# The fifth row tile of an output projection moves across a barrier in a hybrid attention block

**Profiler page.** The page is one execution under the profiler, slowest core; times in us unless marked ns, Lnnn a source line. Parts: engine busy times, 40 slices in busy tenths (PEclk is TensorE's granted clock), DMA queues, the critical chain, the costliest instruction groups (busy, mean ns, idle before and its releaser), DMA issues. The chain is left out here.

```text
span 2165.3 us, 30816 instructions
## 1 busy us (share of the span) xinstructions
PE 2108.8 (97%) x9992; PEld 1741.3 (80%) x9992; DVE 1430.8 (66%) x2103; ACT 1036.5 (48%) x1863; POOL 1091.3 (50%) x892
## 2 busy tenths in 40 slices
PE   8999999899999999989999989999999999999999
PEld 6899999777777777768888878888888888888887
DVE  5788888977655656578676797666634644354463
ACT  6566666567767666644333443333323223222221
POOL 2566665635465766468556666566346710020220
PEclk9999999999999999999999999999999999999999
DMA  7133243687676666665444654444678762233363
GB/s 249 39 111 94 83 121 113 212 250 243 189 212 192 196 188 209 233 197 185 160 140 146 235 191 152 141 145 165 214 242 279 238 206 104 98 136 133 134 221 115
DMA packets 293440, 374.20 MB, mean 173 GB/s; under 512 B 27150, under 2 KB 187118, under 8 KB 291519
## 3 DMA queue, kind: packets, MB, share of 16 engines
q1 hardware_dynamic: 293310, 372.56, 53.3%
HBM read 247.28 MB, written 125.19 MB: 172 GB/s over the span
## 5 line engine op out<-in xcount | busy, mean ns | idle before, releaser
L128 PE MATMUL bank<-f_t_hi,f_w_hi 128*128 128x512 f32 x896 | 350.1, 391 | 14.5 <-DVE f_w_lo L1888 7.5
L128 PE MATMUL bank<-f_t_hi,f_w_lo 128*128 128x512 f32 x896 | 349.1, 390 | 0.0
L128 PE MATMUL bank<-f_t_lo,f_w_hi 128*128 128x512 f32 x896 | 349.1, 390 | 0.0
L128 PE MATMUL bank<-f_w_hi,f_a_hi 128*128 128x512 f32 x896 | 348.5, 389 | 0.0
L128 PE MATMUL bank<-f_w_lo,f_a_hi 128*128 128x512 f32 x896 | 348.5, 389 | 0.0
L128 PE MATMUL bank<-f_w_hi,f_a_lo 128*128 128x512 f32 x896 | 348.5, 389 | 0.0
L2727 POOL TENSOR_TENSOR a_p_lo<-a_prob,a_p_hi 128x512 fp32r<-128x512 f32 (+1 forms) x192 | 233.9, 1229 | 175.5 <-DVE a_p_hi L2872 65.6
L128 PEld LDWEIGHTS bank<-f_t_hi,f_w_hi 128*128 128x128 f32 x896 | 168.5, 188 | 52.8 <-issue 16.5
L2039 POOL TENSOR_TENSOR f_r<-f_r,f_y 128x512 f32<-128x512 f32 x24 | 42.1, 1787 | 325.3 <-DMA f_r<-s_x 325.3
L2140 DVE TENSOR_TENSOR f_a_lo<-f_a_raw,f_a_hi 128x1024 fp32r<-128x1024 f32 x112 | 157.5, 1406 | 73.4 <-ACT f_a_hi L2064 73.2
L128 PEld LDWEIGHTS bank<-f_t_hi,f_w_lo 128*128 128x128 f32 x896 | 168.5, 188 | 35.2
(11 more groups left out here) (340 smaller groups left out, 4832.7 us busy)
## 6 DMA issues: line engine op xcount, KB each, us to landing
f_a_raw<-s_aop SPq DMA_DIRECT2D x112, 512.0 KB, 4.4
w_raw<-in_w_ff SPq DMA_DIRECT2D x64, 512.0 KB, 5.3
s_aop<-f_a SPq DMA_DIRECT2D x128, 256.0 KB, 4.4
s_aop<-f_s SPq DMA_DIRECT2D x96, 256.0 KB, 2.4
f_w_raw<-in_w_ff SPq DMA_DIRECT2D x64, 256.0 KB, 5.7
f_t_raw<-s_hop SPq DMA_DIRECT2D x14, 1024.0 KB, 8.3
f_r<-in_w_ff SPq DMA_DIRECT2D x48, 256.0 KB, 6.2
a_vals<-s_v SPq DMA_DIRECT2D x40, 264.0 KB, 4.8
```

The source lines that it names most:

```text
L128: ins = pe.matmul(out, a, b, start=(first and j == 0), stop=(last and j == n - 1))
```

**Timings so far.**

| | us |
|---|---|
| median of 3 runs | 2167.49 (2166.9 to 2167.51) |
| span of the profiled execution, first to last instruction | 2165.3 |

**Reference program.**

```python
h = rms_norm(x, g_attn)
proj = h @ w_in                          # one projection for three groups of heads
out_a = sliding-window attention, 8 heads of 64     # from proj alone
out_b = chunk-causal latent attention, 4 heads      # softmax over all earlier keys
out_m = attention to a fixed memory of 256, 4 heads
mixed = concat([out_a, out_b, out_m])    # 512 + 256 + 256
x = x + mixed @ w_o                      # the output projection
hf = rms_norm(x, g_ffn)
x = x + square(relu(hf @ w_ff1)) @ w_ff2
```

**Change tried.** Tile 4 is loaded and split in the drain, as a fifth early tile: SP loads its `out_a` into `e_swa` behind the first store of rows, ACT rounds it into a new tile `e_next_hi`, DVE subtracts into `e_next_lo`, which lies where the first tile's rows were (so DVE waits for that tile's store, which has its own semaphore now). Behind the barrier it is visit 0 as before, but it needs no load and no split there. Its eight portions stand in slots -6 to -2, between the chunks of the first two heads, and its second half uses the bank of the later row spreads instead of `pY`, so that the halves need not wait for each other. Its two additions stand in slot 0. The three visits that are left in the first group (tiles 5 to 7) are spread over slots 0 to 21, four slots to a half: visit 1's portions move from slots 6 to 10 to slots 0 to 5, its load from slot -3 to slot -9, and its split on ACT from slot 3 to slot -3. From slot 24 on the table is the same.

```diff
+    next_hi, next_lo = at("next_hi", [P, HP, P], m_at + 8 * KB, F32R), at("next_lo", [P, HP, P], x_at, F32R)
...
-        sp.dma_start(S["x_local"][v * P:(v + 1) * P, :], x2[v][:, :]).then_inc(stored, 16)
+        sp.dma_start(S["x_local"][v * P:(v + 1) * P, :], x2[v][:, :]).then_inc(first_stored if v == 0 else stored, 16)
...
+    def split_next_hi(ac):
+        ac.wait_ge(swa_loaded[NE % 2], 16 * (NE // 2 + 1))
+        ac.activation(next_hi[:, :, :], swa[NE % 2][:, :, :], ACT.Copy).then_inc(next_hi_done, 1)
+
+    def split_next_lo(dve):
+        dve.wait_ge(next_hi_done, 1)
+        dve.wait_ge(first_stored, 16)
+        dve.tensor_tensor(next_lo[:, :, :], swa[NE % 2][:, :, :], next_hi[:, :, :].bitcast(F32), ALU.subtract)
...
     def all_stored(eng):
-        eng.wait_ge(stored, 16 * NE)
+        eng.wait_ge(first_stored, 16)
+        eng.wait_ge(stored, 16 * (NE - 1))
...
                     E["store"](sp, 0)
+                    E["load_swa"](sp, NE)
                     first_loads(sp, R, S, (3, 4))
...
                     E["split_m_hi"](ac, 3)
+                    E["split_next_hi"](ac)
                     exponent(tc)
...
                     latent_low(tb, 1, pD, l_hi, l_lo)
+                    E["split_next_lo"](dve)
                     rotate_latents(tc)
...
-    RAMP = -6
-    visits, portion_slot = [], []
-    LOCAL_OF = (range(NE, 8), range(8, 11), range(11, 13), range(13, NT), ())
+    visits, portion_slot = [(NE, 0)], [-6, -6, -5, -5, -4, -4, -3, -2]
+    LOCAL_OF = (range(NE + 1, 8), range(8, 11), range(11, 13), range(13, NT), ())
...
-        if part == 0:
+        if part == 0 and v:
             put("swa_load", max(first - 9, split_slot[LOCAL[t - NE - 2]] + 1 if t >= NE + 2 else -1000), v)
...
-        put("added", half + later, (v, 0))
-        put("added", last + later, (v, 1))
+        put("added", half + later if v else 0, (v, 0))
+        put("added", last + later if v else 0, (v, 1))
...
         if v < NV - QT:
-            return pY
+            return banks[6] if (v, a) == (0, 1) else pY
...
+                if U == 0:
+                    ac.wait_ge(y_made, 2)
...
-                b, part = m_of(v), visits[v][1]
+                part = visits[v][1]
+                mh, ml = (m_hi[m_of(v)], m_lo[m_of(v)]) if v else (E["next_hi"], E["next_lo"])
...
-                if k == 0 or k == 1 and v in EARLY:
+                if v and (k == 0 or k == 1 and v in EARLY):
                     pe.wait_ge(m_lo_done, split_count(v, k))
```

More of the change, by code:

```diff
@@ L256, in early_visits @@
     x_loaded, stored = [sem(f"x_loaded{v}") for v in range(NE)], ctx.enter_context(nc.semaphore("e_stored"))
+    first_stored, next_hi_done = ctx.enter_context(nc.semaphore("e_first_stored")), sem("next_hi_done")
     def m_split_wait(eng, v):
@@ L342, in early_visits @@
                 first_highs=first_highs, first_lows=first_lows,
+                next_hi=next_hi, next_lo=next_lo, split_next_hi=split_next_hi, split_next_lo=split_next_lo,
                 all_stored=all_stored, store_last=store_last, sems=sems, end=m_at)
@@ L2402, in attend_and_project @@
             continue
-        lo, n = first_slot[u] if u else RAMP, 2 * (len(local) + len(other))
+        lo, n = first_slot[u], 2 * (len(local) + len(other))
         hi = first_slot[u + 1]
@@ L2430, in split_count @@
         if v in EARLY:
-            return v + 1 if k in early(v) else v + 1 + len(EARLY)
-        return v + 1 + (len(EARLY) if v > EARLY[-1] else 0)
+            return v if k in early(v) else v + len(EARLY)
+        return v + (len(EARLY) if v > EARLY[-1] else 0)
     tail = portion_slot[(NV - QT) * 2 * KH]
@@ L2447, in attend_and_project @@
             put("m_split", N + LAG - 1, (v, early(v)))
-        put("m_split", N + LAG + 1 if v in EARLY else tail + 8 if v == NV - 1 else first - 3, (v, tuple(k for k in range(KH) if k not in early(v))))
+        if v:
+            put("m_split", N + LAG + 1 if v in EARLY else tail + 8 if v == NV - 1 else first - 3, (v, tuple(k for k in range(KH) if k not in early(v))))
         later = 1 if v < NV - QT else 0
-        put("added", half + later, (v, 0))
-        put("added", last + later, (v, 1))
+        put("added", half + later if v else 0, (v, 0))
+        put("added", last + later if v else 0, (v, 1))
         last += later
@@ L2648, in sync @@
                 sp.wait_ge(R["front_mo_stored"][t % 2], 16 * (t // 2 + 1))
-                if t >= NE + 2:
-                    sp.wait_ge(m_lo_done, LOCAL[t - NE - 2] + 1)
+                if t > NE + 2:
+                    sp.wait_ge(m_lo_done, LOCAL[t - NE - 2])
                 sp.dma_start(swa[t % 2][:, :, :], S["mix"][:, :, t * P:(t + 1) * P]).then_inc(swa_loaded[t % 2], 16)
@@ L2797, in scalar @@
                 u, g, r = units[U]["u"], U // 4, U % 4
+                if U == 0:
+                    ac.wait_ge(y_made, 2)
                 if u >= 2:
-                    ac.wait_ge(m_lo_done, visit_of[QT * (u - 1) - 1, 1] + 1)
+                    ac.wait_ge(m_lo_done, visit_of[QT * (u - 1) - 1, 1])
                 ac.activation(mixed[u % 2][half * VD:(half + 1) * VD, tile, :], pO[U % 2][0:VD, :], ACT.Copy)
@@ L2811, in scalar @@
                     if v == EARLY[-1]:
-                        ac.wait_ge(m_lo_done, LOCAL[-1] + 1)
+                        ac.wait_ge(m_lo_done, LOCAL[-1])
                     ac.activation(some(m_hi[m_of(v)], ks), some(mixed[t // QT % 2], ks)[:, :, t % QT * P:(t % QT + 1) * P], ACT.Copy).then_inc(m_hi_done, 1)
@@ L2816, in scalar @@
                         E["all_stored"](ac)
-                    ac.wait_ge(swa_loaded[t % 2], 16 * ((t - NE) // 2 + 1))
+                    ac.wait_ge(swa_loaded[t % 2], 16 * ((t - NE + 1) // 2))
                     ac.activation(m_hi[v % 2][:, :, :], swa[t % 2][:, :, :], ACT.Copy).then_inc(m_hi_done, 1)
@@ L2834, in scalar @@
             for j in of("w_split", s):
-                ac.wait_ge(m_lo_done, NV + len(EARLY))
+                ac.wait_ge(m_lo_done, NV + len(EARLY) - 1)
                 if j == P5:
@@ L3019, in tensor @@
                     pe.wait_ge(w_lo_done, k + 1)
-                ins = products(pe, y_bank(v, a)[:, :], [(m_hi[b][:, k, :], m_lo[b][:, k, :], high[:, k, cols_o], low[:, k, cols_o])],
+                ins = products(pe, y_bank(v, a)[:, :], [(mh[:, k, :], ml[:, k, :], high[:, k, cols_o], low[:, k, cols_o])],
                                first=(k == 0), last=(k == KH - 1))
```

**Outcome.** The edit hardly moved the run time (+0.18%).

| | us |
|---|---|
| kernel before, median of 12 runs | 2167.55 (2165.49 to 2170.15) |
| kernel after, median of 12 runs | 2171.03 (2169.05 to 2175.18) |
| ratio after to before | 1.0018, 95% interval 1.0011 to 1.0025 |

The change made the kernel slower: by 3.5 us between the medians, by 0.18% in the ratio, just under the bound of 0.2% and with an interval clear of 1. The forecast was +1.0, with a range up to 2171.6. The profiled execution of after has a span of 2169.0 us, 3.7 above that of before, so the two profiles show the difference at nearly its right size.

What follows compares the result with a forecast made beforehand. PE was taken as the bound in slots 2 to 23, with a hole in front of slot 0. Later slot 2, fewer products, friction and clock: +3.7 - 5.6 + 1.2 + 1.7 = +1.0, so 2168.5 us, range 2165.2 to 2171.6.

Steps and rivals of the forecast that it cites:

- A wait moves forward: Behind the barrier, visit 1's early split waits for the fourth tile's store and tile 5's load; slot 2 begins 3.7 us later.
- The hole: PE's idle stretch in front of slot 0 takes the moved products; with the stall, slot 2 was to begin 3.7 us later.
- the clock: After a stall of 2 us or more PE runs at half speed for a while: +1.7 us, bounds nothing to 3.4.
- The rival without its fall: Stall behind the barrier, but PE goes on at full clock, so 1.7 us falls away: 2166.8, chance 0.30.
- the one in which the products don't fit: Clock falls at 442.5, 24 products at half speed end near 453, slot 2 begins 0.6 later: 2169.1, chance 0.05.
- Slots 2 to 23: PE sets the pace there and loses 24 products, 5.6 us; friction gives back 1.2 us.
- the friction: In slots 2 to 23, ACT's remaining waits for PE's scores give back 1.2 us, from bounds of 0 to 4.9.
- The drain: Ahead of the barrier, ACT's rounding (0.63) and DVE's subtraction (0.68) are hidden in existing waits: nothing added.
- The rival without a stall: Load and store land before needed, slot 2 begins where it did, PE is short of 5.6 us less friction: 2161.9, chance 0.05.
- Two of the forecast's signs: Signs expected in the changed kernel's profile: slot 2 at about 456, slot 24 within 2 us of where it was.

Runs made afterwards that it cites:

- experiments 2: Changed kernel with the split operands' two places swapped, so visit 1's split need not wait for the fourth tile's store; 2171.91, ratio 1.0017 to before.
- version 3: Changed kernel with tile 5's load issued first on SP behind the barrier, the wait for the fourth tile's store kept; 2169.49, ratio 1.0006 to before.
- versions 4: Changed kernel with both edits: split operands' places swapped and tile 5's load first on SP behind the barrier; 2168.22, ratio 1.0000 to before.
- experiment 5: As versions 4, with the subtraction for the fifth tile's low part moved from DVE to POOL; 2169.19, ratio 1.0010 to before.
- 8: As versions 4, with the subtraction on POOL and an own bank for visit 0's first half; 2168.42, ratio 1.0007 to before.
- 1: Changed kernel with visits 1 to 3 back in their old slots, visit 0 still in front of slot 0; 2168.79, ratio 1.0001 to before.
- 6: Kernel before with 22 of visit 0's 24 products left out; 2166.11, ratio 0.9995 to before.
- 10: As 6, with the last tile's four stores of queries and keys issued on SP ahead of the two loads; 2166.95, ratio 0.9995 to before.
- version 7: As versions 4, with a bank of its own for visit 0's first half; 2167.23, ratio 1.0003 to before.

**Why the prediction was right, and where its sum was not.**

**A wait moves forward: right, and it is the cause.** Every link was where the prediction put it, and experiments 2 to 4 show that both late transfers have to go before the split is early. The load went out at 445.92 (foreseen 446.2) and took 5.5 us instead of the 4.2 that I chose from a row of 3.4 to 8.4: it landed at 451.4, a microsecond later than foreseen, though the first score itself came 0.6 later.

**The hole and the clock together: 5.4 foreseen, 5.8 found** (first score to slot 2). Behind the pause, six products, a slot and six more took 4.97 us where the prediction counted 3.5 at full clock; 1.5 for the clock, foreseen 1.7. The rival without its fall is out for this profile; so is the one in which the products don't fit: full clock from 441 to 448. Versions 3, 5 and 8 show that half clock right behind the barrier, its condition, does happen.

**Slots 2 to 23: the friction was mis-sized.** 5.6 less 3.25 is 2.35, not 1.2. Most of it is waits of PE. In slots 2 to 22 they are, after and then before (total, times, longest):

```profile
PE bank L2979 <- DVE a_part_max L2872: 0.9, 2, 0.5
PE bank L128 <- DVE a_m_lo L2905: 0.5, 2, 0.3
PE bank L2979 <- DVE a_part_max L2870: 0.3, 1, 0.3
```

```profile
PE bank L2961 <- issue: 0.3, 1, 0.3
PE bank L128 <- ACT a_srow L2802: 0.2, 1, 0.2
```

That is 1.7 us, against 0.2 before (the 0.3 stands in front of slot 2). So PE now waits for DVE, for its maxima and low parts. The prediction had weighed ACT's waits alone, and these did shrink as foreseen, from 7.6 to 5.8 us. PE's busy time fell by 4.8 instead of 5.6, and most of those 0.8 stand at the same waits, which cost PE more than the idle time that they show:

```profile
484.72 0.28 PE L128 MATMUL bank<-a_p_lo,a_vals 128*66 128x256 f32 x1
484.84 0.28 PE L128 MATMUL bank<-a_p_hi,a_vals 128*66 128x256 f32 x1
485.66 0.35 PE L2979 MATMUL bank<-a_kp_hi,a_q_hi 65*128 65x256 f32 x1 [0.54 <-DVE a_part_max L2872]
```

Products of this kind start 0.12 us apart, and here the next one starts 0.82 later: 0.70 lost for 0.54 shown.

**Slot 24 and beyond: the prediction had nothing there, and 0.7 us is given back.** In all versions with the three visits spread over four slots a half, the stretch to the next spread is 31.7 to 31.8 us; with the old spacing (before, 1, 6, 10) it is 31.0. PE waits there for visit 4's low part, in after and then in before:

```profile
PE bank L128 <- DVE a_m_lo L2905: 2.1, 2, 1.2
```

```profile
PE bank L128 <- DVE a_m_lo L2887: 1.5, 2, 1.3
```

**The drain: "hidden" was wrong by 0.45 us.** The price came from one sister that started at 416.56, ahead of POOL's multiplication, and then it was POOL that took longer, 2.24 us where its other fifteen took 1.84 to 1.86:

```profile
416.72 2.24 POOL L903 TENSOR_TENSOR p_lh<-p_lh,p_g_lat 128x768 f32<-128x768 f32 x1 [1.03 <-DVE p_lh L1339]
```

The trace of before had warned, in the row of the low parts of the second block (min, median, max in ns):

```profile
L2887 DVE TENSOR_TENSOR a_m_lo<-a_swa,a_m_hi x12: 649/684/1509, 446.3 to 871.3; 128x512 fp32r<-128x512 f32 x12
```

The same subtraction takes up to 1.5 us there, and the trace shows when. One of the long ones on DVE, and what POOL had begun before it:

```profile
501.42 1.23 DVE L2887 TENSOR_TENSOR a_m_lo<-a_swa,a_m_hi 128x512 fp32r<-128x512 f32 x1
```

```profile
500.50 1.60 POOL L2727 TENSOR_TENSOR a_p_lo<-a_prob,a_p_hi 128x256 fp32r<-128x256 f32 x1 [1.35 <-PE bank L128]
```

It ends 0.55 us behind POOL's line. Of the 25 subtractions of this line and shape in the trace of before, the 15 that began while POOL was idle took 0.65 to 0.69 us; the ten that began beside a POOL instruction took 0.71 to 1.81, and each ended 0.55 us behind one. And the gap it was to fill was a wait for POOL, that is, the one time at which POOL is sure to be working. The Trainium skill (SBUF — State Buffer, Who interferes with whom) says that a DVE instruction with two inputs in SBUF shares a read port with POOL's instructions that read SBUF, and that the one that starts second stands still until the first ends. The traces agree: the ten subtractions above, the new one with 2.06 us, ending 0.55 behind POOL's line as they do, and in experiment 5 the multiply with 1.39 us, ending 0.15 behind it. The prediction should have held that rule against the gap.

**The rival without a stall was priced wrongly.** It said 2161.9, because slot 2 "begins where it did" and PE is then short of 5.6 us. Measured without a stall: 2168.22 and 2167.23, beside 2168.49 and 2167.21. The table of stretches gives +0.45 + 1.28 - 3.0 + 0.7 = -0.6 for version 7: of the 5.6 us, 3.0 are left in slots 2 to 22, and 2.4 of these are paid elsewhere. For slot 2, the step that failed is the reading of slots 0 and 1 as PE's time: they end when the keys land, so taking eleven of their twelve products out (experiment 6) moves slot 2 by 0.2 us. And the landing itself is later in versions 4 and 7 by some 1.2 us. There, visit 1's rows (512 KB) go out ahead of the load of keys; in before and in 1, 6 and 10 they go out behind it. By the fifteenth of the 16 pieces all profiles part in two groups by that, 11.1 to 11.5 and 11.8 to 12.9 us behind the first score. By the last piece, which is what slot 2 waits for, they overlap, 11.5 to 12.1 and 11.9 to 13.9 (version 3 alone: 11.9 in its first profile, 13.5 in the second). A version that changes only this order was not run, so what makes the landing late stays open.

**The number.** Foreseen +1.0, found +3.7 in the profile: 0.4 in hole and clock, 1.15 in friction, 0.7 beyond slot 24, 0.45 in the drain. Four small costs of one sign, each left at or near its lower bound, two of them taken as nothing. Two of the forecast's signs failed with them: slot 2 begins at 458.58 instead of about 456, and slot 24, by the mark of slot 22's spread, comes 3.2 us later, not within 2. That the result still lies in the range, 0.6 us under its upper end, is in part luck. No version run here can be told from the kernel before as faster.

**What to carry to other kernels.**

A busy engine ahead of a wait proves nothing about what ends that wait: ask when the operand lands, and the work in front may turn out to be free filling, so that moving it away buys nothing. When work is pulled forward across a barrier, the operand of what comes next is pulled forward as well, and a load that was in time becomes the last thing in a full queue. And an idle gap is only a place for new work if the engine that is waited for does not share something with it; look at the spread, not at the median, of the row from which a price is taken.

**What was not expected of the hardware.**

DVE's subtraction of 128x512 with both inputs in SBUF took 2.06 us when it began beside a multiplication on POOL, and 0.65 to 0.69 when POOL was idle as it began; a 128x128 multiply took 1.39 instead of 0.28. Ten such subtractions in the trace of before that began beside a POOL instruction all ended 0.55 us behind one. A load of 192 KB that was issued 1.2 us earlier behind the first score, into a loaded stretch, landed 0.9 us later. Around one and the same pause of 3.13 us the clock fell in one execution of a program and not in another.
